# Filter taps of both directions in one pair of matmuls, absolute sums in column strips, tokens loaded inside the first GEMM

**Profiler page.** The page is one execution under the profiler, slowest core; times in us unless marked ns, Lnnn a source line. Parts: engine busy times, 40 slices in busy tenths (PEclk is TensorE's granted clock), DMA queues, the critical chain, the costliest instruction groups (busy, mean ns, idle before and its releaser), DMA issues. The chain is left out here.

```text
span 3406.2 us, 55466 instructions
## 1 busy us (share of the span) xinstructions
PE 3156.1 (93%) x21670; PEld 2507.6 (74%) x21670; DVE 1629.8 (48%) x2395; ACT 1041.5 (31%) x1585; POOL 1089.0 (32%) x519
## 2 busy tenths in 40 slices
PE   7987788999999989999989899999999989899998
PEld 6855676787878767878668688888887333489987
DVE  6834543421131435311377656555555555467731
ACT  4422332212231623222231332222233334343322
POOL 3432112444434124444122022222232025534433
PEclk9978998999999989999699999999999879999999
DMA  4225334232223012222211111121111111122222
GB/s 137 92 90 173 120 127 155 86 99 86 99 89 116 32 57 88 93 88 96 99 46 53 55 56 62 63 66 62 55 62 50 42 47 41 31 87 87 93 85 86
DMA packets 79900, 277.03 MB, mean 81 GB/s; under 512 B 9388, under 2 KB 12268, under 8 KB 78859
## 3 DMA queue, kind: packets, MB, share of 16 engines
q1 hardware_dynamic: 79179, 274.35, 24.6%
q10 hardware_dynamic: 576, 0.62, 0.1%
HBM read 264.95 MB, written 2.12 MB: 78 GB/s over the span
## 5 line engine op out<-in xcount | busy, mean ns | idle before, releaser
L207 POOL TENSOR_TENSOR weights_low<-weight_ring,weights_high 128x1024 fp32r<-128x1024 f32 x359 | 888.9, 2476 | 1650.9 <-ACT weights_high L201 1650.9
L201 ACT ACTIVATE weights_high<-weight_ring 128x1024 fp32r<-128x1024 f32 x372 | 392.2, 1054 | 853.7 <-PE bank L266 843.4
L264 PE MATMUL bank<-ffn_in_high,weights_low 128*128 128x258 f32 (+2 forms) x1408 | 438.4, 311 | 10.6 <-DVE ffn_in_low L470 6.6
L266 PE MATMUL bank<-ffn_in_high,weights_high 128*128 128x258 f32 (+2 forms) x1408 | 437.7, 311 | 0.0
L265 PE MATMUL bank<-ffn_in_low,weights_high 128*128 128x258 f32 (+2 forms) x1408 | 437.4, 311 | 0.0
L264 PEld LDWEIGHTS bank<-ffn_in_high,weights_low 128*128 128x128 f32 x1408 | 266.7, 189 | 26.8 <-issue 7.1
L265 PEld LDWEIGHTS bank<-ffn_in_low,weights_high 128*128 128x128 f32 x1408 | 267.3, 190 | 14.8
L266 PEld LDWEIGHTS bank<-ffn_in_high,weights_high 128*128 128x128 f32 x1408 | 266.1, 189 | 14.2
L264 PE MATMUL bank<-mlp_down_high,weights_low 128*128 128x512 f32 x512 | 201.1, 393 | 8.0 <-DVE mlp_down_low L570 8.0
L264 PE MATMUL bank<-mlp_in_high,weights_low 128*128 128x512 f32 x512 | 202.5, 395 | 6.2 <-DVE mlp_in_low L470 6.2
L265 PE MATMUL bank<-mlp_in_low,weights_high 128*128 128x512 f32 x512 | 200.9, 392 | 0.0
(11 more groups left out here) (563 smaller groups left out, 6372.9 us busy)
## 6 DMA issues: line engine op xcount, KB each, us to landing
weight_ring<-in_mod SPq DMA_DIRECT2D x96, 512.0 KB, 4.4
weight_ring<-in_ffn_up SPq DMA_DIRECT2D x88, 512.0 KB, 3.5
weight_ring<-in_mlp_up SPq DMA_DIRECT2D x64, 512.0 KB, 3.4
weight_ring<-in_mlp_down SPq DMA_DIRECT2D x64, 512.0 KB, 3.4
weight_ring<-in_ffn_down SPq DMA_DIRECT2D x44, 512.0 KB, 3.4
weight_ring<-in_gdn_in SPq DMA_DIRECT2D x32, 512.0 KB, 3.4
weight_ring<-in_dswa_in SPq DMA_DIRECT2D x27, 512.0 KB, 3.5
weight_ring<-in_fh_in SPq DMA_DIRECT2D x16, 512.0 KB, 3.5
```

The lines of the kernel that those rows point to most:

```text
L201: act.activation(self.high[:, (g.s0 + at) % SPLIT, 0:g.floats], raw, ACT.Copy).then_inc(self.high_ready, 1)
L207: pool.tensor_tensor(self.low[:, slot, 0:g.floats], self.ring[:, (g.c0 + at) % RING, 0:g.floats], self.high[:, slot, 0:g.floats], ALU.subt ...
L264: pe.matmul(bank, wl, ah, start=start, stop=False)
L266: return pe.matmul(bank, wh, ah, start=False, stop=stop)
```

**Starting point.**

| what | value |
|---|---|
| median of the timed runs | 3413.66 us |
| the profiled execution, its time and its span | 3408.02 us, 3406.2 us |
| TensorE busy, share of the span | 3156.1 us, 93% |
| VectorE, ScalarE, GpSimd busy | 48%, 31%, 32% |
| mean granted TensorE clock | 0.951 |
| transfers from 3.4 to 13.6 us (tokens, 4 weight chunks, constants) | between 314 and 501 GB/s, mostly about 400 GB/s |
| first high part (ScalarE), first low part (GpSimd) of a weight chunk | 15.23 us for 1.06 us, 16.36 us for 2.36 us |
| first matmuls of the GEMM, eight token tiles at three matmuls | 1.28 us a tile up to 23.4 us, 0.70 us a tile from there |
| filter stage, first transfer issued, last VectorE instruction ends | 1649.43 us, 1724.41 us |
| its first tap matmul | 1653.09 us |
| squares and their sums for the token norm on VectorE | 2.28 us and 4.28 us at 1694.70 us |
| reciprocal for the norm, then scaling of 8 token tiles on VectorE | 3.35 us at 1711.87 us, 5.39 us at 1715.26 us |

**Computes.**

```python
h = rmsnorm(x, norm_mix[0])
proj = h @ w_in                       # 1024 x 4096, then a convolution and silu
```

```python
h = jnp.sin(f * (z @ w1 + b1)); h = jnp.sin(f * (h @ w2 + b2)); h = jnp.sin(f * (h @ w3 + b3))
h = h @ w4                            # (L, 64) @ (64, 1024)
h_fwd = h[:, :D_HYENA] * decay
h_bwd = h[:, D_HYENA:] * decay
two_sided = concatenate([h_fwd, zeros((1, D_HYENA)), h_bwd[:0:-1]])
two_sided = two_sided / jnp.sum(jnp.abs(two_sided), axis=0, keepdims=True)
return jnp.fft.rfft(two_sided, axis=0)
```

**Patch.**

- The load stage is gone. Tokens come in 8 transfers of 256 KB with a semaphore each, behind the first weight chunk; the other constants follow behind the next three chunks, and parameters come from ScalarE's queue. The high part of the tokens is made tile by tile as they arrive.
- The last filter layer's sines are made on 128 partitions (twice the same 64), and the filter weights of the two directions lie on partitions 0 to 63 and 64 to 127. They are loaded in the stage of the feed-forward part before. The matmuls of the two directions use different rows of TensorE.
- The decay is loaded once for both directions; the one value that differs is cleared by VectorE.
- The absolutes are the moving operand now. Ones in 32 columns are the stationary operand, and the sums go to four strips of 32 partitions of a bank; at the end the strips are copied to SBUF and folded by 4 small matmuls for each stream.
- Two groups of spectrum banks instead of three. The token norm's squares and sums stand ahead of the blocks, its root behind the absolutes, its scaling is spread over the first four groups.

```diff
@@ -220,10 +220,10 @@
             act.wait_ge(self.chunk_done, g.c0 + g.count - SPLIT + 1)
             self.split_high(act, g.next, 0, 0, 0)
-    def split_high_first(self, act, g, norm):
+    def split_high_first(self, act, g, norm, begun=False):
         first = [lambda n=n: self.split_high(act, g, n, n, 0) for n in range(SPLIT + 1)]
...
             for k in range(KD):
+                if self.arrived:
+                    act.wait_ge(self.arrived[k], 16)
                 act.activation(parts[0][:, k, 0:n], x[:, k, :], ACT.Copy, scale=gain[:, k:k + 1]).then_inc(self.rounded, 1)
     def square(self, act):
...
         acc = core.ps[4:6]
         taps = core.params("conv").rearrange("p (n j) -> p n j", j=CONV)
         TAPS_ORDER = CONV * g.per
-        with core.stage("gdn_in", "loaded", "drained", "convolved", "silued", "dve_order", *Norm.SIGNALS) as (
-                block, loaded, drained, convolved, silued, dve_order, *sems):
-            norm.signals(sems)
+        with core.stage("gdn_in", "loaded", "params_loaded", "cond_loaded", "cond_cleared", "drained", "convolved", "silued", "dve_order", *ARRIVED,
+                        *Norm.SIGNALS) as (block, loaded, params_loaded, cond_loaded, cond_cleared, drained, convolved, silued, dve_order, *sems):
+            norm.arrived = sems[:KD]
+            norm.signals(sems[KD:])
             @block.sync
             def _(sp):
+                core.stream_weights(sp, 1 - RING)
+                for k in range(KD):
+                    sp.dma_start(core.x[:, k, :], a["x"][:, k, :]).then_inc(norm.arrived[k], 16)
+                core.stream_weights(sp, 0)
                 load_beside(sp, loads, loaded)
                 core.stream_weights(sp, g.c0 + g.count)
                 sp.wait_ge(loaded, 16 * len(loads))
             @block.vector
             def _(dve):
                 order0 = Order(dve, dve_order)
+                dve.memset(cond[:, :, :], 0.0).then_inc(cond_cleared, 1)
+                dve.memset(core.ones[:, :], 1.0)
+                dve.memset(core.eps[:, :], EPS)
                 order0(dve.memset(padded[:, :, :], 0.0))
                 dve.sem_inc(drained, RING)
                 dve.sem_inc(silued, 2)
...
             @block.scalar
             def _(act):
-                first = core.split_high_first(act, g, norm)
+                act.dma_start(par[:, :], a["params"]).then_inc(params_loaded, 16)
+                act.dma_start(cond_in[:, :, :], a["cond"]).then_inc(cond_loaded, 16)
+                core.split_high(act, g, 0, 0, 0)
+                act.wait_ge(params_loaded, 16)
+                first = core.split_high_first(act, g, norm, begun=True)
                 core.split_high(act, g, first, first, 0)
                 AHEAD = first + 1
...
                     tile(n, n, 0, gate_z[:, n - QKV_TILES, :])
+                act.wait_ge(cond_loaded, 16)
+                act.wait_ge(cond_cleared, 1)
+                act.activation(cond[:, :, 0:2], cond_in[:, :, :], ACT.Silu)
...
+    ROWS = (W, W, 2 * W)
+        for dst, src in ((self.z, "filter_z"), (self.w1, "filter_w1"), (self.w23, "filter_w23"), (self.w4, "filter_w4")):
-        weights, src = (self.w23[:, layer - 1, :], self.sn) if layer else (self.w1[:, :], self.z)
+        rows = self.ROWS[layer]
+        weights, src = (self.w23[:, layer - 1, 0:rows], self.sn[0:self.W, :]) if layer else (self.w1[:, :], self.z)
+            last = pe.matmul(bank[0:rows, 0:hi - lo], weights, src[:, lo:hi], start=True, stop=True)
+        rows = self.ROWS[layer]
+        u, kk = self.u[0:rows, :], self.kk[0:rows, :]
+        bias, freq = self.core.params("filt", layer, 1)[0:rows], self.core.params("filt", 3, 1)[0:rows]
+            o.add(dve.tensor_scalar(u[:, lo:hi], bank[0:rows, 0:hi - lo], bias, freq, ALU.add, ALU.mult))
...
     with ExitStack() as ctx:
         sb = lambda name, shape: core.sb("filt_" + name, shape, ctx)
-        w4, decay = sb("w4", [FilterSines.W, 2 * FT]), sb("decay", [P, 2, BLOCKS, FT])
+        decay = sb("decay", [P, BLOCKS, FT])
         f = sb("taps", [P, 2, BLOCKS, FT])
-        ab = sb("abs", [P, 2, FT])
-        odd = sb("odd_sums", [P, 3, FT])
+        ab = sb("abs", [P, 2, 2, FT])
+        odd = sb("odd_sums", [P, 2, FT])
+        strip_sums, share = sb("strip_sums", [P, 2, FT]), sb("share", [P, 2])
         ps = core.ps
         G = FT // P
-        GROUP = lambda g: ((ps[0], ps[1]), (ps[5], ps[7]), (ps[2], ps[3]))[g % 3]
-        names = (*[f"decay_loaded{b}" for b in range(BLOCKS)], "w4_loaded", "dft_loaded", "tap_sums", "tapped", "absed", "summed", "mixed",
-                 "spectra", "odd_ready", "taken", "dve_order")
+        STRIPS = 4
+        N = 2 * BLOCKS
+        TAPS = lambda b, d: ps[2 - 2 * (b % 2) + d]
+        GROUP = lambda g: ((ps[0], ps[1]), (ps[2], ps[3]))[g % 2]
+        strip = lambda s, j: (ps[4], ps[5])[s][P // STRIPS * j:P // STRIPS * (j + 1), :]
+        FOLDED = ps[7]
+        half = lambda d: slice(FilterSines.W * d, FilterSines.W * (d + 1))
+        nx, nout, tokens, gain, _, _ = norm.streams[0]
+        names = (*[f"decay_loaded{b}" for b in range(BLOCKS)], "dft_loaded", "tap_sums", "tapped", "cleared", "absed", "summed", "strips_kept", "folded",
+                 "mixed", "spectra", "odd_ready", "taken", "dve_order")
         with core.stage("filter", "loads_done", *names, *Norm.SIGNALS) as (block, loads_done, *sems):
             norm.signals(sems[len(names):])
-            (*decay_loaded, w4_loaded, dft_loaded, tap_sums, tapped, absed, summed, mixed,
-             spectra, odd_ready, taken, dve_order) = sems[:len(names)]
+            (*decay_loaded, dft_loaded, tap_sums, tapped, cleared, absed, summed, strips_kept, folded,
+             mixed, spectra, odd_ready, taken, dve_order) = sems[:len(names)]
             @block.sync
             def _(sp):
-                sp.dma_start(w4[:, :], a["filter_w4"]).then_inc(w4_loaded, 16)
                 for b in range(BLOCKS):
-                    sp.dma_start(decay[:, :, b, :], a["filter_decay"][:, :, b, :]).then_inc(decay_loaded[b], 16)
+                    sp.dma_start(decay[:, b, :], a["filter_decay"][:, b, :]).then_inc(decay_loaded[b], 16)
                 dft.load(sp, dft_loaded)
-                sp.wait_ge(tap_sums, 2 * BLOCKS)
+                sp.wait_ge(tap_sums, BLOCKS)
                 load_beside(sp, loads, loads_done)
                 sp.wait_ge(loads_done, 16 * len(loads))
             @block.tensor
             def _(pe):
-                pe.wait_ge(w4_loaded, 16)
+                def taps(b):
+                    if b >= 2:
+                        pe.wait_ge(tapped, 2 * (b - 1))
+                    for d in range(2):
+                        last = pe.matmul(TAPS(b, d)[:, :], sn[half(d), b * P:(b + 1) * P], w4[half(d), :], start=True, stop=True)
+                    last.then_inc(tap_sums, 1)
                 def add_absolutes(b):
                     s = PARITY_BLOCKS[b][0]
+                    lo, L, b0, nb = STREAMS[s]
+                    pe.wait_ge(absed, b + 1)
                     for d in range(2):
-                        pe.wait_ge(absed, 2 * b + d + 1)
-                        for c in range(G):
-                            col = 2 * (G * s + c)
-                            last = pe.matmul(ps[4][:, col:col + 2], ab[:, d, c * P:(c + 1) * P], core.ones[:, 0:2], start=b + d + c == 0,
-                                             stop=b == BLOCKS - 1 and d == 1 and c == G - 1)
-                        last.then_inc(summed, 1)
+                        n = 2 * (b - b0) + d
+                        last = pe.matmul(strip(s, n % STRIPS), core.ones[:, 0:P // STRIPS], ab[:, b % 2, d, :], start=n < STRIPS,
+                                         stop=n >= 2 * nb - STRIPS)
+                    last.then_inc(summed, 1)
+                def fold(s):
+                    pe.wait_ge(strips_kept, s + 1)
+                    for c in range(G):
+                        col = 2 * (G * s + c)
+                        last = pe.matmul(FOLDED[:, col:col + 2], strip_sums[:, s, c * P:(c + 1) * P], share[:, :], start=True, stop=True)
+                    last.then_inc(folded, 1)
+                taps(0)
+                taps(1)
+                norm.tensor(pe)
                 for b in range(BLOCKS):
-                    for d in range(2):
-                        n = 2 * b + d
-                        if n >= 2:
-                            pe.wait_ge(tapped, n - 1)
-                        pe.matmul(ps[2 + d][:, :], sn[:, b * P:(b + 1) * P], w4[:, d * FT:(d + 1) * FT], start=True, stop=True) \
-                          .then_inc(tap_sums, 1)
+                    if b >= 2:
+                        taps(b)
                     if b:
                         add_absolutes(b - 1)
                 add_absolutes(BLOCKS - 1)
                 pe.wait_ge(dft_loaded, 16 * dft.loads)
+                pe.wait_ge(tapped, N)
                 for p, (s, ft) in enumerate(BANDS):
```

(169 more changed lines are left out.)

**Estimate beforehand.** The prediction saw two places where TensorE does little for the end: the load before the first GEMM (10 us saved) and the filter stage (23 us). Together 33 us off 3413.66 gave 3380.5 us, range 3371 to 3395.

**Outcome.** New time over old: 0.989, so faster.

| | before | after |
|---|---|---|
| median of the timed runs | 3413.4 us (3403.31 to 3414.55, 4 runs) | 3372.62 us (3371.77 to 3374.01, 4 runs) |
| span of the profiled execution | 3406.2 us | 3370.0 us |
| mean granted TensorE clock | 0.951 | 0.957 |
| first matmul of the first GEMM | 19.41 us | 9.81 us |
| filter stage, first transfer to the next stage's first high part | 1649.43 to 1725.22, 75.8 us | 1644.11 to 1692.43, 48.3 us |

The ratio is 0.989 with a 95% interval of 0.9877 to 0.9903: about 41 us faster by the medians, 36.2 us by the two spans. The two places that were changed account for 9.6 us (19.41 to 9.81) and 27.5 us (75.8 to 48.3).

A forecast was written before the change was run, and what follows sets the result against it.

The forecast's parts named there:

- The term of the filter stage: Filter stage, 1649.4 to 1724.4 us before: paired taps and sums and moved token scaling end it near 1701 us, saving 23 us.
- The start: Load before the first GEMM: TensorE starts at about 9 us instead of 19.41 us, saving 10 us.
- Pairs overlap: Filter stage blocks: tap and sum matmuls on separate rows or columns overlap, a pair costing 1.8 us at the low clock.
- The case of pairs one after the other: Filter stage: pairs run serially, a block stays at about 7 us, saving some 15 us (3398 us); chance one in ten.
- The loop of 3.3 us: Filter stage blocks: taps, absolutes, sums and next taps take about 3.3 us per block at the low clock.
- the spectra's 20 us: Filter stage: spectra begin at 1677 instead of 1695.9 us and keep their 20 us, plus 2 us of folds.
- The norm's place: Filter stage: VectorE's square sums (6.6 us) come before the taps; the 5.39 us token scaling no longer stands behind the spectra.

**Why the prediction was right, and where its sizes were off.**

The forecast was 3380.5 us, 33 us faster, with a range of 3371 to 3395 us; the kernel took 3372.62 us, 41 us faster (ratio 0.989, 0.9877 to 0.9903). The direction and the main mechanism held. The term of the filter stage was too small, since the clock rose where the forecast held it low.

**The main cause.** In the filter stage before, TensorE set the pace of six blocks (42.8 of 46.5 us busy). The tap matmuls of both directions, 64 rows each, now run on separate rows side by side, and the absolute sums run in separate strips of columns. With both undone in the kernel after, the stage took 68.4 us instead of 48.3 and the kernel 3395.4 us instead of 3372.6: 20 of the stage's 27.5 us are the pairs'. That includes the clock, which rose in the blocks only with both of them. The new start gives 9 to 10 us more: alone in the kernel before, it took 3401.6 us against 3410.7.

**The start: right.** The step said that without the wait for all loads TensorE would begin at about 9 us instead of 19.41, saving 10 us. It began at 9.81 us, 9.6 us earlier, and did not starve: the last token tile came at 11.5 us.

**Pairs overlap: right, and a little dearer.** The step took overlap from matmuls elsewhere in the kernel that use 64 rows or 32 columns, and 1.8 us for a pair at the low clock. Measured at that clock were 2.08 us for the taps (3.78 us when put back on the same rows) and 1.92 us for the sums. The Trainium skill, TensorEngine Tiling (Array Packing), section Overview, says that a contraction of at most 64 rows allows two tiles and up to twice the speed; the trace agrees, with 1.8 times (3.78 to 2.08 us).

**The case of pairs one after the other: the time came out, by luck.** The forecast gave it 15 us of saving, 3398 us. Its own terms do not add up to that: six blocks of 7 us instead of the 3.5 us that it had allowed (1656 to 1677 us for six) cost 21 us, which leaves 12 of its 33. The kernel with neither pair took 3395.4 us against 3410.5 us, 15.1 us faster; there the pairs' loss is 20.1 us in the stage, out of a gain that is larger than the forecast one.

**The loop of 3.3 us and the spectra's 20 us: mis-sized, by the clock.** The step held TensorE at its low clock through the blocks, as before, and let the spectra keep their time. At that clock 3.3 us was too short, even by its own two pairs of 1.8 us: the block that ran low took 3.86 us (1655.78 to 1659.64). But the granted clock rose from 0.50 to 1.00 within the fourth block's taps, and the next blocks took 2.34 us (to 1661.98) and 2.64 us (to 1664.62), the last at VectorE's pace. The two errors pull against each other, and that the spectra began 26.2 us into the stage where 27.6 were forecast is in part luck. From their first matmul to the end of the last, folds included, they took 19.2 us (1670.26 to 1689.48), not 22: from the first matmul to the first copy of odd sums it was 3.74 us (1670.26 to 1674.00), where the kernel before needed 5.64 us (1695.88 to 1701.52). The stage gained 27.5 us where 23 were forecast. Without the rise, by the 5 us estimated below, it would have gained some 22.

**How much hangs on that clock.** With only the taps back on the same rows the stage took 12.2 us more, with only the sums as before 13.7 us more, and both kernels stayed at 0.50 through all blocks. Of the 12.2 us some 7 are matmul time (1.7 us for each of four blocks, 5.56 less 3.86) and the other 5 the clock; this split is an estimate. The Trainium skill, TensorE: Matmul & The Clock Gate, Part 1, says that "the default state is throttled, and activity releases the throttle". The trace agrees in kind with both pairs, where the stage begins at 0.50 and rises to 1.00 as the work goes on. It does not with the taps on the same rows: TensorE's records covered 35.1 of 36.5 us there, and the clock stayed at 0.50. Why it rose with both pairs and not with one was not tested.

**The norm's place: right in kind.** The step had the scaling off the stage's end at the price of 6.6 us on VectorE ahead of its first work on taps, and that began 6.6 us into the stage (1650.71 against 1644.11 us). With the norm back where it stood, the stage took 53.1 us instead of 48.3. What is left of the 27.5 us beside the pairs' 20.1 and this 4.8, 2.6 us, has no run of its own, and is what is left of two differences that were measured in different kernels. The weights that are loaded a stage early may have a share: the first tap matmul began 3.7 us after the first transfer before and at once after. That is not shown, for in the kernel after VectorE is busy with the norm's sums for the first 6.6 us in any case.

**The rest of the 41 us.** Start and filter stage together are 37.1 us in the profiles, and the spans differ by 36.2. The medians differ by 41, or by 38 against the 3410.7 us that the kernel before took in a later set of runs; it varied from 3403 to 3419 us over this study. One stage of it, the gated delta stage, took 151 us at a granted clock of 0.93 in one profile and 157 us at 0.89 in another of the same work. The 4 us between 37 and 41 are not shown to belong to the change.

**What to carry to other kernels.**

Where TensorE is filled with float32 matmuls that use half the rows or a quarter of the columns, look first at whether two of them can lie side by side, on other rows or other columns and in other banks; two pairs took a block from 7.2 us to 3.9 us at the same clock. Price such a change at both clocks, since with both pairs the clock rose: the stage lost 12 to 14 us, not 7, when either pair went. And look for the engine that comes next: at the high clock it was VectorE, with 2.65 us a block. A first stage that only waits for its loads can be dissolved into the first GEMM if the order of the transfers is the order of use.

**What was not expected of the hardware.**

- With one pair undone TensorE stayed at a granted clock of 0.50 for 36.5 and 38.7 us, with records over 35.1 and 34.7 us of them. With both pairs it left that clock some 16 us into the stage, although TensorE had a larger share of idle time there (11.53 us busy of the first 15.50).
- With the norm where it stood, a wait of 5.76 us within the spectra was enough for four matmul records to take 3.39 us instead of 1.96; the granted clock was 0.58 in 1691.0 to 1694.5 us and 1.00 ahead of the wait.
- A row's granted clock can mislead where the span begins. The row below of the kernel after says 1.00, but its first matmuls stand 0.43 us apart (10.37 to 10.80 us) and the later tiles of three 0.70 us, 0.23 us each:

```profile
9.80:23.90 14.10, 13.81 (x48) 10.67 (x48) 10.78 (x10) 9.16 (x9) 5.46 (x2) 1.00 0.73 268
```
